# First layer of a three-layer model on one core: six products side by side, behind tiles normalized pair by pair

**Profiler page.** The page is one execution under the profiler, slowest core; times in us unless marked ns, Lnnn a source line. Parts: engine busy times, 40 slices in busy tenths (PEclk is TensorE's granted clock), DMA queues, the critical chain, the costliest instruction groups (busy, mean ns, idle before and its releaser), DMA issues.

```text
span 2991.0 us, 44134 instructions
## 1 busy us (share of the span) xinstructions
PE 2855.5 (95%) x18104; PEld 2237.7 (75%) x18104; DVE 1725.8 (58%) x2265; ACT 694.4 (23%) x1185; POOL 1544.7 (52%) x940
## 2 busy tenths in 40 slices
PE   3999998999999999989999989999999999899998
PEld 2766776888877767778888767777777777688786
DVE  5688877666335764464443375675466547472352
ACT  2344311100013442111000124233323333210001
POOL 2424567677755234565666634344434434556663
PEclk8999999999999999999999999999999999999999
DMA  7523543244323111232223211112112212222221
GB/s 258 142 88 127 178 169 136 110 150 147 141 99 91 34 59 64 71 113 85 93 96 106 96 64 54 53 68 66 47 60 67 68 52 67 78 79 97 92 99 57
DMA packets 100031, 285.45 MB, mean 95 GB/s; under 512 B 25998, under 2 KB 33934, under 8 KB 99598
## 3 DMA queue, kind: packets, MB, share of 16 engines
q1 hardware_dynamic: 83232, 274.75, 26.6%
q10 hardware_dynamic: 16622, 8.21, 1.3%
HBM read 280.76 MB, written 6.06 MB: 96 GB/s over the span
## 4 chain that ended last, share of the span: by engine, by line
PE 85%; DVE 10%; issue 2%; ACT 1%; DMA 1%; DVEq 0%; POOL 0%; ACTq 0%; POOLq 0%
PE ps L325 24%; PE ps L327 23%; PE ps L326 22%; PE ps L1206 3%; PE ps L1035 3%; PE ps L1045 2%; PE ps L1055 2%; PE ps L1251 1%; DVE dB L1930 1%; DVE mg L1559 1%; DMA raw<-in_weights_dram 1%; DVE kkB L1938 1%; PE ps L1348 1%; DVE raw L1450 1%; DVE vB L1874 1%
## 5 line engine op out<-in xcount | busy, mean ns | idle before, releaser
L525 POOL CAST wR<-raw 128x1024 fp32r<-128x1024 f32 (+3 forms) x468 | 496.8, 1061 | 1375.2 <-PE ps L327 1269.6
L527 POOL TENSOR_TENSOR wR<-raw,wR 128x1024 fp32r<-128x1024 f32 (+3 forms) x468 | 1053.0, 2250 | 37.5
L325 PE MATMUL ps<-hR,wR 128*128 128x512 f32 x2320 | 945.3, 407 | 58.6 <-DVE hR L1494 54.8
L327 PE MATMUL ps<-hR,wR 128*128 128x512 f32 x2320 | 910.7, 393 | 0.0
L326 PE MATMUL ps<-hR,wR 128*128 128x512 f32 x2320 | 910.7, 393 | 0.0
L325 PEld LDWEIGHTS ps<-hR,wR 128*128 128x128 f32 x2320 | 439.2, 189 | 175.3 <-issue 84.9
L327 PEld LDWEIGHTS ps<-hR,wR 128*128 128x128 f32 x2320 | 438.8, 189 | 94.4
L326 PEld LDWEIGHTS ps<-hR,wR 128*128 128x128 f32 x2320 | 440.1, 190 | 87.3 <-issue 4.8
L1450 DVE CUSTOM_DVE_ANT_0 raw<-raw,cs 128x1024 f32<-128x1024 f32 x96 | 164.5, 1731 | 18.8 <-DMA raw<-in_weights_dram 11.2
L325 PE MATMUL ps<-act_f,wR 128*128 128x512 f32 x352 | 137.9, 392 | 0.0
L327 PE MATMUL ps<-act_f,wR 128*128 128x512 f32 x352 | 137.1, 390 | 0.0
(11 more groups left out here) (358 smaller groups left out, 4125.4 us busy)
## 6 DMA issues: line engine op xcount, KB each, us to landing
raw<-in_weights_dram SPq DMA_DIRECT2D x490, 512.0 KB, 3.3
raw<-in_weights_dram SPq DMA_DIRECT2D x50, 128.0 KB, 2.4
raw<-in_weights_dram SPq DMA_DIRECT2D x16, 256.0 KB, 2.9
bias_copies<-bias_rows ACTq DMA_DIRECT2D x2, 1905.0 KB, 10.0
bias<-bias_copies ACTq DMA_DIRECT2D x16, 224.0 KB, 7.7
xT<-in_x_dram SPq DMA_DIRECT2D x1, 2048.0 KB, 12.1
out_dram<-xT SPq DMA_DIRECT2D x4, 512.0 KB, 2.7
raw<-in_weights_dram SPq DMA_DIRECT2D x4, 192.0 KB, 2.9
```

The source lines that it names most:

```text
L325: mm(out, w_hi, r_hi, start=first, stop=False)
L327: return mm(out, w_lo, r_hi, start=False, stop=last)
L525: nc.gpsimd.tensor_copy(wR[:, u, 0, 0:cols], raw[:, r % RING, 0:cols]).then_inc(hi_done, 1)
L527: nc.gpsimd.tensor_tensor(wR[:, u, 1, 0:cols], raw[:, r % RING, 0:cols], wR[:, u, 0, 0:cols], ALU.subtract).then_inc(tile_ready, 1)
```

**Starting point.**

| what | value |
|---|---|
| median of 3 runs | 2995.93 us (2990.95 to 2996.49) |
| the profiled execution: its time, its span | 2992.76 us, 2991.0 us |
| TensorE busy, of the span | 2855.5 us, 95% |
| VectorE, GpSimd, ScalarE busy | 58%, 52%, 23% |
| granted TensorE clock in 30 to 45, 45 to 60, 60 to 75 us | 0.58, 0.51, 1.00 |
| x from issue to landing | 12.1 us |
| squares of x begin | 17.30 us |
| bias and mask added by VectorE | 90.46 us, 5.05 us long |

**Computes.**

```python
mod = silu(c) @ ada_w + ada_b                    # 6 groups of 1024 values, from one vector c
sh_m, sc_m, g_m, sh_f, sc_f, g_f = split(mod, 6)
h = rms_norm(x, norm_mix_g) * (1 + sc_m) + sh_m  # 512 x 1024
proj = h @ w_in                                  # first of all q, k, v of neighborhood attention
o_na = neighborhood_attention(qa, ka, va, na_rpb)
```

**Change tried.** x is loaded ahead of the weights. The first eight weight transfers each bring three column blocks of 128 from three weight tiles, for two k-steps (768 columns); they alternate with the four modulation tiles of those two k-steps. VectorE forms shift and gain one tile at a time and normalizes each. TensorE makes the first six products side by side in banks 0 to 5, k-step by k-step. The two turns come behind all six; the copies of the bias rows and the loads of the bias start later on ScalarE's queue, from behind the norm.

```diff
-RAW = [("mod", j) for j in range(N_FIRST)]
-RAW.insert(N_FIRST - 2, ("tile", 0))
+RAW = []
+for k_ in range(0, KD, 2):
+    RAW += [("tile", k_), ("tile", k_ + 1)] + [("mod", k_ + dk + row) for dk in range(2) for row in (0, KD)]
...
             sp.dma_start(cs[:], c.broadcast_to([P, D])).then_inc(s_c, 16)
+            sp.dma_start(xT[:], x).then_inc(s_x, 16)
...
+                if what == "tile" and n < KD:
+                    at = N_ADA + tile
+                    source = weights[at:at + 3, :, col:col + 2 * P].rearrange("m p n -> p m n")
+                    sp.dma_start(raw[:, r % RING, 0:cols].rearrange("p (m n) -> p m n", m=3), source).then_inc(raw_ready[r % RING], 16)
+                    continue
...
+                if l == 0:
+                    act.wait_ge(s_rows, 32)
+                    copy_rows(0)
+                round_h(2 * KD * l, SH_M, l == 0)
...
                     A(hR[:, 0, k, :], full, ACT.Identity, bias=lm[:, shift + k:shift + k + 1]).then_inc(h_rounded, 1)
+                    if with_bias and k >= 4:
+                        load_bias(0, (k - 4,))
...
+            def first_products():
+                for k in range(0, KD, 2):
+                    for dk in range(2):
+                        pe.wait_ge(h_ready, k + dk + 1)
+                        for part in range(2):
+                            slot = need_tile(Count(k + part))
+                            for m in range(3):
+                                p, col = 3 * part + m, (2 * m + dk) * P
+                                mm = three_passes(MM, ps[:, FIRST_BANKS[p], :], weight(slot, 0, col), weight(slot, 1, col),
+                                                  h_hi(k + dk), h_lo(k + dk), k + dk == 0, k + dk == KD - 1)
+                                if m == 2 and dk:
+                                    mm.then_inc(tile_used, 1)
+                                elif k + dk == KD - 1:
+                                    mm.then_inc(first_done, 1)
...
-                pair_of_products((TI, TI + 1), PR, H, 0 if l else 4)
-                for p in range(2, FIRST):
-                    fill(8)
-                    if p < 4:
-                        turn(p - 2)
+                if l:
+                    pair_of_products((TI, TI + 1), PR, H)
+                    for p in range(2, FIRST):
+                        fill(8)
+                        if p < 4:
+                            turn(p - 2)
+                else:
+                    first_products()
+                    pe.wait_ge(s_in, 16 * 4)
+                    for j in range(2):
+                        evacuated(pe, Count(FIRST_BANKS.index(PT + j)))
+                        turn(j)
...
-            rows_done = modulate(0, N_FIRST)
-            dve.wait_ge(s_in, 16 * 7)
...
+            def first_rows(k):
+                modulate(2 * k, 2, MOD_ORDER)
+                dve.wait_ge(ada_used, 2 * k + 2)
+                both = slice(SH_M + k, SC_M + k + 1, SC_M - SH_M)
+                v(V.tensor_tensor(lm[:, both], mod[:, both], adab[:, both], ALU.add))
+                v.sync()
+                v(V.scalar_tensor_tensor(gs[:, 0, k:k + 1], lm[:, SC_M + k:SC_M + k + 1], 1.0,
+                                         lvec[:, V_MIX + k:V_MIX + k + 1], ALU.add, ALU.mult))
+                v.sync()
+
+            def first_tile(k):
+                V.scalar_tensor_tensor((tmp, hf)[k % 2], xT[:, k, :], gs[:, 0, k:k + 1], rs, ALU.mult, ALU.mult
+                                       ).then_inc(full_ready, 1)
...
+                dve.wait_ge(h_rounded, k + 1)
+                V.scalar_tensor_tensor(hR[:, 1, k, :], (tmp, hf)[k % 2], lm[:, SH_M + k:SH_M + k + 1], hR[:, 0, k, :],
+                                       ALU.add, ALU.subtract).then_inc(h_ready, 1)
...
+            for k in range(3):
+                first_rows(k)
+            take_root(Count(0))
+            first_tile(0)
+            first_tile(1)
+            for k in range(3, KD):
+                first_rows(k)
+                first_tile(k - 1)
+            first_tile(KD - 1)
```

More of the change, by code:

```diff
@@ L111, in ends @@
     return out
+FIRST_BANKS = (0, 1, 2, 3, 4, 5)
+FIRST_DONE = (0, 1, 3, 4)
 ENDS = ends()
@@ L123 @@
 PARTS = sum(not last for *_, last in PRODS)
+G_MORE = KD - FIRST
 G_OUT = len(SLOTS)
@@ L127 @@
 G_LAYER = G_DOWN + 3 * KD
-G_B2 = DEPTH * G_LAYER
+G_B2 = DEPTH * G_LAYER + G_MORE
 def mix_products():
@@ L192, in modulation @@
         done += PRODS[p][2]
-    places = [(("step", s), 3 if s >= MLA else 1, starts[s]) for s in range(STEPS_ATT)]
-    places += [(("post", m), 1, PRODS[PIDX["mla", m]][3]) for m in range(KD)]
+    places = [(("step", s), 3 if s >= MLA else 1, starts[s] + G_MORE) for s in range(STEPS_ATT)]
+    places += [(("post", m), 1, PRODS[PIDX["mla", m]][3] + G_MORE) for m in range(KD)]
     left = N_ADA - N_FIRST - sum(n for _, n, _ in places)
-    places += [(("gu", j), left * (j + 1) // KF - left * j // KF, G_GU + 2 * j) for j in range(KF)]
+    places += [(("gu", j), left * (j + 1) // KF - left * j // KF, G_GU + G_MORE + 2 * j) for j in range(KF)]
     for place, n, slot in places:
@@ L208 @@
 DUE, AFTER = modulation()
-RAW = [("mod", j) for j in range(N_FIRST)]
-RAW.insert(N_FIRST - 2, ("tile", 0))
-for g_ in range(G_USED):
-    if g_:
-        RAW.append(("tile", g_))
+RAW = []
+for k_ in range(0, KD, 2):
+    RAW += [("tile", k_), ("tile", k_ + 1)] + [("mod", k_ + dk + row) for dk in range(2) for row in (0, KD)]
+MOD_ORDER = [n for what, n in RAW if what == "mod"]
+for g_ in range(KD, G_USED):
+    RAW.append(("tile", g_))
     RAW += [("mod", N_FIRST + n) for n, after_ in enumerate(AFTER) if after_ == g_]
@@ L218, in ring_source @@
 def ring_source(g):
+    if g < KD:
+        return T_IN + 3 * (g % 2), P * (g - g % 2), 6 * P
     if g >= G_OUT2:
@@ L223, in ring_source @@
         return MIX_SLOTS[g - G_B2]
-    l, n = divmod(g, G_LAYER)
+    l, n = divmod(g - G_MORE, G_LAYER)
     if n >= G_OUT:
@@ L436, in build @@
             "relu_ready", "mlp_ready", "xf_ready"))
-        s_in = sem("s_in")
+        s_x, s_vec, s_in = sem("s_x"), sem("s_vec"), sem("s_in")
+        first_done = sem("first_done")
         m_full, m_rounded = sem("m_full"), sem("m_rounded")
@@ L494, in _ @@
             sp.dma_start(cs[:], c.broadcast_to([P, D])).then_inc(s_c, 16)
+            sp.dma_start(xT[:], x).then_inc(s_x, 16)
             for r, (what, n) in enumerate(RAW):
                 if r == RING:
-                    for dst, src in ((xT, x), (adab, ada_b), (vl, vec1), (vecx, vecx_in), (colmask, tables1["colmask"]),
-                                     (ident, tables1["ident"]), (blk, tables1["blk"])):
+                    for dst, src in ((adab, ada_b), (vl, vec1)):
+                        sp.dma_start(dst[:], src).then_inc(s_vec, 16)
+                    for dst, src in ((vecx, vecx_in), (colmask, tables1["colmask"]), (ident, tables1["ident"]),
+                                     (blk, tables1["blk"])):
                         sp.dma_start(dst[:], src).then_inc(s_in, 16)
-                if r == RAW_AT["tile", 3]:
+                if r == RAW_AT["tile", KD]:
                     for dst, src in ((tab, tables1["axial"]), (tabm, tables1["rope"])):
@@ L505, in _ @@
                     if before == "mod":
-                        sp.wait_ge(ada_used, number + 1)
+                        sp.wait_ge(ada_used, (MOD_ORDER.index(number) if number < N_FIRST else number) + 1)
                     else:
@@ L540, in _ @@
             A(ctanh[:], cs[:], ACT.Tanh, scale=0.5).then_inc(cs_tanh, 1)
-            act.wait_ge(s_rows, 32)
             def copy_rows(l):
@@ L555, in load_bias @@
                                       bass.AP(dram_copies, first, [[BIAS_ROWS - 1, GRID], [127, 14], [1, GRID]])).then_inc(s_bias, 16)
-            copy_rows(0)
-            act.wait_ge(s_in, 16 * 7)
+            act.wait_ge(s_x, 16)
             def square(src, q):
@@ L578, in inverse_root, with round_h @@
                 A(rs, rt, ACT.Exp, scale=-0.5).then_inc(root_ready, 1)
-            def round_h(H, shift):
+            def round_h(H, shift, with_bias=False):
                 for k in range(KD):
@@ L601, in _ @@
             for l in range(DEPTH):
-                Q, R, PR, TI = 24 * l, R_LAYER * l, P_LAYER * l, G_LAYER * l
+                Q, R, PR, TI = 24 * l, R_LAYER * l, P_LAYER * l, G_LAYER * l + G_MORE
                 norm(Count(Q), Count(R), Count(PR - KD))
-                round_h(2 * KD * l, SH_M)
+                if l == 0:
+                    act.wait_ge(s_rows, 32)
+                    copy_rows(0)
+                round_h(2 * KD * l, SH_M, l == 0)
                 def ended(p):
                     slot, last = PRODS[p][3:]
-                    if last:
+                    if l == 0 and p in FIRST_DONE:
+                        act.wait_ge(first_done, FIRST_DONE.index(p) + 1)
+                    elif l == 0 and p < FIRST:
+                        act.wait_ge(tile_used, KD - 1 + p // 3)
+                    elif last:
```

(62 more changed lines are left out.)

**After the run.** About level: a run takes 0.18% less time than it did.

The changed kernel takes 2989.52 us (median of 19 runs, 2985.5 to 2992.02) against 2994.29 us before (19 runs): a ratio of 0.9982, 95% interval 0.9975 to 0.9988. That is 4.8 us, or 3.6 to 7.5 us by the interval, where some 20 were forecast. The profiled execution took 2985.63 us with a span of 2983.7 us, 7.3 us less than the span before.

What follows compares the result with a forecast made beforehand. TensorE was taken to wait for normalized tiles at the start: first tile near 29 us, pairs used up from 39 to 71 us, then 3 us; scores near 74 us, 20 us sooner, so 2976 us, range 2966 to 2988.

Steps and rivals of the forecast that it cites:

- the start: Ahead of the first weight matmul: first tile ready near 29 us, 27 us sooner than in the kernel before.
- the first pair: First two k-steps of the six products: estimated to be used up by 39 us.
- the two turns of the v tiles and the last copy: Behind the six products, ahead of the first scores: they add 3 us, which puts the scores near 74 us.
- a gain before the scores reaches the end: Behind the products TensorE is nearly always busy, so the scores' 20 us gain should reach the kernel's end.
- The inverse root: In the norm of x, ahead of the first tile: there near 24 us instead of 31.5 us.
- the time of the tiles: In the six products: first pair used up by 39 us, last by 71 us, instead of 64 at full supply.
- VectorE standing still beside a conversion: In the tile stage: VectorE stands still during GpSimd's conversions, 3.15 us for a row that else takes 1.23.
- the ring behind the conversions: Four transfer slots: a later pair's rows follow two weight tiles, converted only after TensorE has used the pair two before.
- 7 us of delay: In the six products, from conversions and ring: last pair used up by 71 us instead of 64 at full supply.
- The case that the forecast had named against itself: VectorE, GpSimd and ring in series, some 15 us a pair, late bias: scores near 95, 2997 us; slower had chance 0.05.

**Why the prediction was wrong.**

The forecast was that the first scores come 20 us sooner, at 74 us instead of 94.3, and that the kernel takes 2976 us (range 2966 to 2988). The scores came 8.1 us sooner, at 86.2 us, and the kernel took 2989.5 us. The direction was right; the size was off by a factor of four in the median. Of the 12.2 us by which the scores came later than forecast, the start is 5.1 and the three pairs of tiles behind the first pair are 8.6; the two turns of the v tiles and the last copy took 1.4 us where 3 were put down.

**That a gain before the scores reaches the end** held wherever the bias wasn't in the way. With layer 0's bias traffic left out the scores came 12.1 us sooner than before and the total fell by 11 us; with the conversions of the first eight tiles left out too, 21.5 us and 20 us. The changed kernel itself is the exception: 8.1 us at the scores and 7.3 us between the two profiled spans, but 4.8 us between the medians. Its runs lie 6.5 us apart, those of the kernels without the bias traffic 1 to 5 us. Why the median lost 2 to 3 us more than the profile shows was not settled.

**The start** was forecast for 29 us and came at 34.1; the first pair was used up at 44.1 us instead of 39, so it took the 10 us that the forecast gave it. The inverse root, due at 24 us, came at 26.9, because with x ahead in the transfers the small load of the bias rows landed 8.9 us after its issue instead of 5.3, and the tanh stands behind it on ScalarE (12.16 us against 8.59). But it was not the root that the first tile waited for: the rows of tile 2, which stand ahead of it on VectorE, were reduced only at 31.3 us instead of 27, the first of them behind a wait of 2.38 us for its transfer, the last in 2.32 us beside a conversion.

**The step that failed is the time of the tiles**: first pair used up by 39 us and last by 71, that is 32 us for three more pairs. They took 40.6 us, from 44.1 to 84.7. The forecast had named the right pieces (VectorE standing still beside a conversion, the ring behind the conversions) and priced them as 7 us of delay beside TensorE's own 25 us; it was 15.6 us. They are the pace itself. VectorE has sixteen rows, sixteen steps of tiles and the waits for ScalarE's rounding in one series, and GpSimd's conversions take their turns in the same series; of the 62 us from 18 to 80 us VectorE waited only 5 us for a transfer. The case that the forecast had named against itself, all of it in series at some 15 us a pair, was nearly what happened: 50.6 us for four pairs, 12.6 us each.

**The main cause** of the small gain is thus that the change sets GpSimd's conversions between the modulation rows on VectorE, where the two engines hold each other up. With the bias traffic out of the way, taking the first eight tiles' conversions away moved the scores from 82.25 to 72.8 us and the total from 2983.7 to 2975.2 us; halving VectorE's rows instead moved the scores to 77.2 us and the total to 2978.8 us. The traces say the same: from the scaling of `c` to the last tile VectorE's instructions took 39.9 us without those conversions and 49.1 us with them, and its waits for rows didn't shrink (7.1 against 6.0 us). What they don't part is how much of it comes from ring slots that then fall free 2.6 us sooner. The Trainium skill, page "SBUF — State Buffer", section "SBUF: two separate sides", describes this for a VectorE instruction with two inputs in SBUF, as the row reduction has, against a GpSimd instruction that reads SBUF: an exclusive lock on a port pair that the two share, so that whichever starts first holds it to its end and the other blocks. The trace agrees: a row of 1.23 us took 2.85 us beside a conversion, and that conversion's subtraction 2.70 us instead of 1.80.

The order of VectorE's work has a part in it too, and its size is open. Tile 3 had its rows at 39.7 us and was ready only at 51.7, because tile 2 and the rows of tile 4 stand ahead of it on VectorE. With each tile normalized right behind its own rows the products ended 7.1 us sooner, at 77.7 us, and the last tile was ready at 73.4; this didn't reach the end, for the reasons below, and it wasn't run alone without the bias traffic. Turning the order of rows and tiles in the ring around brought the last tile no sooner (79.3 us).

**The second cause** is the bias traffic of layer 0, which the change moved into this stage and which the forecast had only in its case against itself. Without it the last tile was ready 5.0 us and the scores came 3.9 us sooner, and the total fell by 5.9 us. One part of it is a hold: two bias loads kept ScalarE's queue 6.0 us ahead of the rounding of the last tile, and VectorE waited 3.1 us longer for it than for the others. The other is a second wall: the bias landed at 85.7 us and the first softmax began 5.3 us sooner than before, whatever the products did. When each tile was normalized right behind its rows, the products ended 7.1 us sooner, TensorE then waited 3.29 us for ScalarE behind two bias loads, the scores came 4.0 us sooner and the total stayed at 2989.5 us: the bias still landed at 86.1 us, and the second scores waited 2.36 us for the first softmax. In the changed kernel itself this wall didn't yet count: TensorE reached the second scores (94.25 us) without a wait. Loading the bias four tiles earlier didn't help either: the first softmax began 3.3 us sooner, but the loads then held earlier tiles up, the scores came only 0.3 us sooner, and the time was 2988.9 us.

With both causes taken away the scores came at 72.8 us and the kernel took 2975.2 us, close to the forecast of 74 us and 2976 us. So the forecast fits a stage in which the conversions and the bias cost nothing, and that isn't the stage that was built; since the forecast had 7 us of delay by conversions and the ring in it, and a start at 29 us where this one came at 32.2, the agreement is partly luck.

A smaller term was missing altogether. TensorE began tiles 0, 3 and 7, behind waits of 9.85, 3.42 and 3.26 us, at a pitch of 0.43 us a matmul and came back to 0.23 us after seven to nine. The granted clock was 0.50 from 34.2 to 37.8, from 51.9 to 54.7 and from 79.1 to 81.9 us, the lower of its two levels (1.2 instead of 2.4 GHz), and 1.00 right behind each. That is 1.4 to 1.7 us each time, 4.6 us in all, of TensorE's time; before, there was one such start. Only the last of them stood directly ahead of the scores: behind the other two TensorE soon waited for a tile again (3.42 and 1.53 us).

**What to carry to other kernels.**

Before work of two engines is interleaved, look in the trace of the kernel before for places where both are busy: if each one's instructions grow by what the other's still need, add their times in one series, and compare that sum, not the longest of them, with the work that is to hide them. When a transfer is moved, ask what waits for its landing and what stands behind its issue on the same queue, since both can become the next wall as soon as the first one is gone. An earlier first instruction says little; the last tile is what has to come sooner: here the first matmul came 22 us earlier and the last tile 13 us later.

**What the runs showed of the hardware.**

Issuing a transfer can hold an engine's queue for microseconds. With the bias loads (224 KB each) behind tiles 4 to 7, in pairs, the first two pairs took 1.30 to 1.60 us to issue in three kernels, the third and fourth 2.50 to 8.31 us, and what stood behind them on ScalarE waited. The distance from the pair before doesn't tell which: 5.0 us behind it one pair took 1.30 us (with the rows ahead of the tiles in the ring) and another 5.99 us (in the changed kernel). What does was not tested. Even tiny instructions of VectorE wait for a conversion's end: a copy of 21 columns took 1.67 us beside one and 0.16 us alone. And between VectorE's two steps of a tile lies a round trip over ScalarE of 0.8 us, 6.4 us for the eight tiles, which none of the orders tried hid because the steps were issued back to back. The kernel before began the next tile's first step in between and had no such wait.
